# Tile 0's output product moved to two other PSUM banks and partly into its attention; second norm after the first head's choice

**Profiler page.** One profiled execution on the slowest core, in us unless ns is written; L12 is line 12 of the kernel. 1 busy time (PEld: TensorE's weight loads), 2 busy tenths in 40 slices (PEclk: granted clock), 3 DMA queues, 4 the chain that ended last, 5 costly groups with the idle time before them and its releaser, 6 DMA issues.

```text
span 988.0 us, 13730 instructions
## 1 busy us (share of the span) xinstructions
PE 722.6 (73%) x4153; PEld 358.9 (36%) x4153; DVE 691.0 (70%) x1734; ACT 400.2 (41%) x1150; POOL 617.0 (62%) x593
## 2 busy tenths in 40 slices
PE   7989977756887879876459775867686588665444
PEld 3557545412444546544113332323132244221101
DVE  3644938987697644899977698999964355677442
ACT  1252234232665661333334434653456343243322
POOL 0200675777677775476778766767767556767770
PEclk9999998778999999998878979778777789786555
DMA  9963799999999999999999999999999999999996
GB/s 355 290 241 107 276 412 413 409 413 408 411 409 387 393 411 402 390 389 374 356 385 390 407 407 407 407 403 406 409 403 407 413 414 419 410 409 410 405 409 253
DMA packets 122636, 375.96 MB, mean 381 GB/s; under 512 B 16251, under 2 KB 40915, under 8 KB 118724
## 3 DMA queue, kind: packets, MB, share of 16 engines
q0 software_dynamic: 83568, 303.44, 78.0%
q1 hardware_dynamic: 38660, 71.44, 19.7%
q10 hardware_dynamic: 336, 0.22, 0.1%
HBM read 372.86 MB, written 2.50 MB: 380 GB/s over the span
## 4 chain that ended last, share of the span: by engine, by line
DVE 26%; DMA 21%; PE 21%; POOL 18%; issue 8%; SPq 3%; ACT 2%; POOLq 0%; DVEq 0%
PE bank L483 14%; DMA rows<-in_peer_v,eid 11%; POOL rows L2211 8%; DVE rows L1618 6%; PE acc L483 5%; POOL rows L2229 5%; DMA rows<-in_peer_u,eid 4%; DMA more_u<-in_peer_u,eid 2%; DVE ql_t L1957 2%; SPq L2300 2%; DVE small L1956 2%; DMA z<-in_cache_kv 2%; PE bank L486 2%; DVE more_u L1618 1%; POOL x L2229 1%
## 5 line engine op out<-in xcount | busy, mean ns | idle before, releaser
L483 PE MATMUL acc<-rows,spread 128*64 128x512 f32 (+1 forms) x1124 | 331.6, 708 | 142.6 <-DMA rows<-in_peer_v,eid 114.2
L2211 POOL DMA_INDIRECT rows<-in_peer_v,eid x254 | 270.0, 1063 | 101.7 <-issue 70.7
L2229 POOL DMA_INDIRECT rows<-in_peer_u,eid x184 | 193.4, 1051 | 81.2 <-issue 49.3
L483 PEld LDWEIGHTS acc<-rows,spread 128*64 128x64 f32 (+1 forms) x1124 | 84.0, 156 | 312.2 <-issue 237.6
L1618 DVE CUSTOM_DVE_ANT_0 rows<-rows,xr_odd 128x1024 f32<-128x1024 f32 x95 | 116.1, 1222 | 36.6 <-DMA rows<-in_peer_u,eid 35.9
L1618 DVE CUSTOM_DVE_ANT_0 rows<-rows,xr_even 128x1024 f32<-128x1024 f32 x89 | 108.4, 1219 | 40.2 <-DMA rows<-in_peer_u,eid 39.3
L1224 ACT ACTIVATE spread<-wide_consts,wts 128x64 f32<-128x64 f32 (+1 forms) x288 | 83.7, 337 | 4.7
L2229 POOL DMA_INDIRECT first_u<-in_peer_u,eid x37 | 39.0, 1054 | 71.7 <-DVE eid L2043 47.3
L483 PE MATMUL acc<-more_v,spread 128*64 128x512 f32 (+1 forms) x140 | 70.4, 696 | 17.9 <-DMA rows<-in_peer_v,eid 11.4
L1215 ACT ACTIVATE gelus<-dots 128x2 f32<-128x2 f32 x144 | 28.6, 199 | 115.7 <-DVE dots L1618 115.2
L1217 ACT ACTIVATE wts<-gelus,gate 128x1 f32<-128x1 f32 x288 | 69.1, 287 | 4.7
(11 more groups left out here) (302 smaller groups left out, 1209.8 us busy)
## 6 DMA issues: line engine op xcount, KB each, us to landing
wring<-in_w_pq SPq DMA_DIRECT2D x8, 1024.0 KB, 9.6
wring<-in_cache_ckv SPq DMA_DIRECT2D x40, 128.0 KB
rows<-in_w_in SPq DMA_DIRECT2D x2, 2048.0 KB, 14.9
wring<-in_w_pq SPq DMA_DIRECT2D x2, 2048.0 KB
wring<-in_w_out SPq DMA_DIRECT2D x4, 1024.0 KB, 11.0
z<-in_w_pq SPq DMA_DIRECT2D x4, 1024.0 KB, 8.3
wring<-in_cache_kv SPq DMA_DIRECT2D x32, 128.0 KB, 14.0
rows<-in_peer_v,eid POOLq DMA_INDIRECT x254, 12.6
```

The lines of the kernel that those rows point to most:

```text
L483: return T.matmul(o, lhsT=l, rhs=r, start=start, stop=stop, skip_group_check=True)
L2211: nc.gpsimd.indirect_dma_start(out=v_ring[V_PLACE[n]], out_offset=None, in_=inp["peer_v"], in_offset=bass.IndirectOffsetOnAxis(ap=eid[t][: ...
L2229: nc.gpsimd.indirect_dma_start(out=u_ring[U_PLACE[n]], out_offset=None, in_=inp["peer_u"], in_offset=bass.IndirectOffsetOnAxis(ap=eid[t][: ...
```

**Timings so far.**

- time, median of 3 runs: 991.99 us (989.71 to 993.39)
- time of the profiled execution: 989.9 us
- its span: 988.0 us
- PE / DVE / POOL / ACT busy: 73% / 70% / 62% / 41%
- DMA, mean: 381 GB/s, 375.96 MB
- chain that ended last, by engine: DVE 26%, DMA 21%, PE 21%, POOL 18%, issue 8%

**Computes.**

```python
mix = jnp.concatenate([mla_prompt(q_lat, q_rope, c_kv, k_rope, w_uv[l]),
                       dsa_prompt(q_b, k_b, v_b, q_i, k_i, w_i, rel_bias)], axis=-1)
hp = hp + mix @ w_out[l]
hp = peer_block(hp, g_ffn[l], w_pq[l], peer_keys[l], peer_u[l], peer_v[l])
...
def peer_ffn(x, w_pq, sub_keys, u_emb, v_emb):     # x = rmsnorm(h, g_ffn)
    ...
        q = (xc @ w_pq).reshape(c, PEER_HEADS, 2, PEER_HALF)
        s = jnp.einsum('chpd,hpkd->chpk', q, sub_keys).astype(jnp.float32)
        sv, si = lax.top_k(s, PEER_TOPK)
        ...
        cv, ci = lax.top_k(cand, PEER_TOPK)
        eid = jnp.take_along_axis(cid, ci, axis=-1)
        gate = jax.nn.softmax(cv, axis=-1)
        act = jax.nn.gelu(jnp.einsum('chkd,cd->chk', u_emb[eid], xc), approximate=False)
        return jnp.einsum('chk,chkd->cd', (gate * act.astype(jnp.float32)).astype(xc.dtype), v_emb[eid])
```

**Change tried.** Tile 0's output product no longer takes banks of the ring: its two halves stand in the two banks of `xr_even`, with two semaphores of their own (`first_wo_done` for the product, `first_x_added` for the addition to x). The first four of eight terms of each half are placed between the steps of the attention, in place of some of the steps of tile 1's projection, which go behind the first head's queries. ScalarE takes the exponentials of a group before it copies the turned probabilities of the group before it, and VectorE adds both masks first. The queries of the first head are multiplied in the order of the halves of x, the second half first; the second half of x is turned before the output product's last two terms. The norm of the tokens (with g_ffn, now loaded to `more_v`) and their layout over the partitions (`replicate`, to `xr_even` and `xr_odd`) come after the first head's choice, ahead of the second head's; GpSimd's first gather of `peer_v` waits for that norm.

```diff
...
             def first_turn(c):
-                read_done(pe, ("wo", c, 0))
+                pe.wait_ge(first_x_added, 2 - c)
                 b = take(pe, ("x2", 0, c))
                 for j in range(4):
                     k = 4 * c + j
...
                 logits(*steps[0])
                 if t == 0:
-                    next_tiles_z(0, 1, 2)
                     logits(*steps[1])
-                    next_tiles_z(0, 2, 5)
+                    next_tiles_z(0, 1, 4)
                     probs(0, *steps[0])
                     logits(*steps[2])
+                    probs(1, *steps[1])
                     attend(0, *steps[0])
-                    next_tiles_z(0, 5, 6)
-                    probs(1, *steps[1])
                     logits(*steps[3])
                     attend(1, *steps[1])
+                    read_done(pe, ("om", 0))
+                    pe.wait_ge(loose_in, 16 * 4)
+                    first_wo_product(1, 0, 2)
                     probs(2, *steps[2])
+                    first_wo_product(0, 0, 2)
                     attend(2, *steps[2])
-                    for g in range(2):
-                        read_done(pe, ("om", g))
-                    pe.wait_ge(loose_in, 16 * 4)
-                    first_wo_product(1, 0, 4)
                     probs(3, *steps[3])
-                    first_wo_product(0, 0, 2)
+                    read_done(pe, ("om", 1))
+                    first_wo_product(1, 2, 4)
                     attend(3, *steps[3])
                     first_wo_product(0, 2, 4)
+                    read_done(pe, ("od", 0, 0))
                     read_done(pe, ("od", 0, 1))
                     return
                 for n in range(2 * HG[t] + 1):
...
             def first_wo_product(c, first, end):
-                b = banks[turn["wo", c, 0] % NRING] if first else take(pe, ("wo", c, 0))
-                if c == 0:
+                b = xr_even[:, 512 * c:512 * c + 512]
+                if c == 0 and first == 0:
                     pe.wait_ge(out_0_in, 16 * 4)
                 for k in range(first, end):
                     if c == 0:
                         for h in range(2):
                             i = mm(b[:, CW * h:CW * h + CW], mix_t[0][:, k, :], quarter(OUT_0, h, k), k + h == 0, k == 7)
                     else:
-                        i = mm(b[:, :], mix_t[0][:, k, :], loose[k // 2][:, 512 * (k % 2):512 * (k % 2) + 512], k == 0, k == 7)
+                        i = mm(b, mix_t[0][:, k, :], loose[k // 2][:, 512 * (k % 2):512 * (k % 2) + 512], k == 0, k == 7)
                 if end == 8:
-                    full(i, ("wo", c, 0))
+                    i.then_inc(first_wo_done, 1)
             def wo_product(c, t):
...
                 pe.wait_ge(keys_in, 16)
                 def queries(h, b, first, end):
-                    for q, k in [(q, k) for q in range(2) for k in range(8)][first:end]:
-                        i = mm(b[:, q * 128:(q + 1) * 128], first_pq[h][:, k, q * 128:(q + 1) * 128], xt[0][:, k, :], k == 0, k == 7)
+                    order = [(q, k) for ks in (range(4, 8), range(4)) for q in range(2) for k in ks]
+                    for n, (q, k) in [*enumerate(order)][first:end]:
+                        i = mm(b[:, q * 128:(q + 1) * 128], first_pq[h][:, k, q * 128:(q + 1) * 128], xt[0][:, k, :], n == 0, k == 3)
                     return i
                 def scores(h, part):
...
                         i = mm(b[:, q * 128:(q + 1) * 128], qp_t[0][:, 2 * h + q, :], keys_t[:, 2 * h + q, :])
                     full(i, ("sc", part, 0))
-                full(queries(0, take(pe, ("pq", "a", 0)), 0, 16), ("pq", "a", 0))
+                read_done(pe, ("x2", 0, 1))
+                b = take(pe, ("pq", "a", 0))
+                queries(0, b, 0, 4)
+                first_turn(0)
+                queries(0, b, 4, 8)
+                read_done(pe, ("x2", 0, 0))
+                full(queries(0, b, 8, 16), ("pq", "a", 0))
                 second = take(pe, ("pq", "b", 0))
                 queries(1, second, 0, 3)
                 scores(0, "a")
                 full(queries(1, second, 3, 16), ("pq", "b", 0))
-                next_tiles_z(1, 1, 2)
+                next_tiles_z(0, 4, 5)
                 scores(1, "b")
             def query_product(c, t):
...
                             full(mm(b[:, :], one_row, g_ffn_row[:, 512 * half:512 * half + 512]), ("g", t, half))
                     share(W_IN)
                 if t == 0:
-                    for c in (1, 0):
-                        first_wo_product(c, 4, 8)
+                    first_wo_product(1, 4, 8)
+                    first_wo_product(0, 4, 6)
                     first_turn(1)
-                    next_tiles_z(0, 6, 7)
-                    first_turn(0)
-                    next_tiles_z(1, 0, 1)
-                    read_done(pe, ("x2", 0, 0))
+                    first_wo_product(0, 6, 8)
                 else:
                     experts.closer(4)
                     for half in range(2):
                         read_done(pe, ("g", t, half))
                     transpose_x(t, "x2")
                     share(W_IN)
-                read_done(pe, ("x2", t, 1))
+                if t:
+                    read_done(pe, ("x2", t, 1))
                 for c in range(4):
                     if t == 0 and c == 0:
                         first_query_product()
                         for q in range(4):
                             z_product_of_sample(q)
-                            next_tiles_z(q, (7, 2, 0, 0)[q], 8)
+                            next_tiles_z(q, (5, 0, 0, 0)[q], 8)
                     else:
                         query_product(c, t)
                     if t == 1 or t == 2 and c % 2:
...
                     copy(("vv",), v_up, b[:, :])
                     A.activation(small[:, 14:15], eps, ACT.Exp)
                     exps(0, *steps[0])
+                    exps(1, *steps[1])
                     turned(0, *steps[0])
-                    exps(1, *steps[1])
+                    turned(1, *steps[1])
                     act.wait_ge(bias_row_out, 16 * 3)
                     outputs(*steps[0])
-                    turned(1, *steps[1])
                     exps(2, *steps[2])
                     outputs(*steps[1])
+                    exps(3, *steps[3])
                     turned(2, *steps[2])
-                    exps(3, *steps[3])
                     outputs(*steps[2])
                     turned(3, *steps[3])
                     outputs(*steps[3])
...
                 square_ready.send(mean_square(h, DM, 4, o), ("h", t))
                 root_ready.wait(dve, ("h", t))
                 link(V, V.reciprocal(a, a))
-                if t == 0:
-                    dve.wait_ge(g_first_in, 16)
-                    link(V, norm(h, first_u[:, :], o, 4))
                 for c in range(2 if t else 0):
                     b, half = ready(dve, ("g", t, c)), slice(512 * c, 512 * c + 512)
                     drained(norm(h[:, half], b[0:n, :], o[:, half], 4), ("g", t, c))
...
                     read_done(dve, ("z", 3, 0))
                     first_ready.send(copies(0), "qb")
                     add_mask(0)
+                    add_mask(1)
                     logits(0, *steps[0])
-                    add_mask(1)
                     logits(1, *steps[1])
                     normalised(0)
                     normalised(1)
...
                     dve.wait_ge(y_out, 16)
                 for c in (0, 1) if t else (1, 0):
                     share(W_IN)
-                    b = ready(dve, ("wo", c, t))
+                    if t:
+                        b = ready(dve, ("wo", c, t))
+                    else:
+                        dve.wait_ge(first_wo_done, 2 - c)
+                        b = xr_even[:, 512 * c:512 * c + 512]
                     for q in range(4 if t == 2 else 1):
                         w = 128 if t == 2 else 512
                         h = x[t][0:n, c * 512 + q * w:c * 512 + (q + 1) * w]
                         i = V.tensor_tensor(h, h, b[32 * q:32 * q + n, 0:w], ALU.add)
-                    drained(i, ("wo", c, t))
+                    if t:
+                        drained(i, ("wo", c, t))
+                    else:
+                        i.then_inc(first_x_added, 1)
                     share(W_IN)
-                for c in range(2):
+                for c in range(2 if t else 0):
                     read_done(dve, ("wo", c, t))
+                if t == 0:
+                    dve.wait_ge(first_x_added, 2)
                 if t == 0:
                     dve.wait_ge(consts_in, CONSTS_IN)
                     b = ready(dve, ("x2", 0, 0))
...
                         best_keys(t, 2 * c, 2, ("sc", c, t))
                         choose(t, c + 1, lambda: experts.advance(CHOOSE))
                     else:
-                        replicate(0, [1])
                         best_keys(t, 0, 1, ("sc", "a", 0))
                         ready(dve, ("pq", "b", 0))
```

(15 more changed lines are left out.)

**After the run.** New time over old: 0.9928, so faster.

| | before | after |
|---|---|---|
| time, median | 992.06 us (6 runs, 989.71 to 995.02) | 984.34 us (6 runs, 983.41 to 987.28) |
| ratio of the times | | 0.9928, 95% interval 0.9909 to 0.9947 |
| profiled execution: time, span | 989.9, 988.0 us | 984.96, 982.7 us |
| first gather | 101.98 us | 97.04 us |
| last gather of `peer_u` | 957.00 us | 952.27 us |

The change made the kernel 0.72% faster. The busy time by stretch answers the earlier trace rows: stretch, length; PE, PEld, DVE, ACT, POOL; granted clock, DMA share, GB/s.

A forecast was written before the change was run, and what follows sets the result against it. DMA engines, full from 126 us to near the end, bound the kernel, their stream started by the first gather. Terms of 2.5, 0.9 and 2 us sum to 5.4, 4.8 kept: 987.2 us, range 984.0 to 991.0.

The forecast's parts named there:

- the one for more than 0.5% faster: Whole kernel: faster by over 0.5%, chance 0.46; within 0.5% had 0.48, slower 0.06.
- The path: Tile 0's start: TensorE's attention, output product, queries, scores and choice set the first gather; its gain reaches the end nearly whole.
- The sum: Tile 0's start: all gains together bring the first gather 5.4 us earlier, from 101.98 to near 96.6 us.
- the product's terms in the gaps: TensorE, 60 to 80 us: output product terms fill about 2.5 us of 2.84 us of gaps.
- a projection step that moves behind the queries: TensorE, ahead of the output product: one projection step moves behind the queries, about 0.9 us.
- hiding the turning of x: TensorE, behind the output product: half the queries hide the turning of x's other half, estimated at 2 us.
- The norm and the longer layout on VectorE: Between first choice and second head: norm 1.28 us, two more copies 1.39 us; dot products only about 2.5 us earlier.
- the prediction's way to 994 us: Gathers: buffers free too late, GpSimd stalls on `z1_done` and the dots; start's gain lost with 2 us more; no separate chance.
- 4.8 of 5.4 us: End of kernel: of the first gather's 5.4 us gain, 4.8 us is kept in the time.

**Why the prediction was right.**

The forecast was 987.2 us in a range of 984.0 to 991.0 us; the time was 984.34 us, 7.7 us under the 992.06 of the kernel before (ratio 0.9928, 0.9909 to 0.9947). The way was right, and the time lies 0.34 us inside the end of the range: of the chances, the one for more than 0.5% faster came true, which had 0.46 against 0.48 for no more than that. The main cause is the start of the stream of gathers: tile 0's first gather came at 97.04 us instead of 101.98, and from 103 to 965 us the DMA engines are at 0.99 to 1.04 of their time, with none to win or lose. With the whole change kept and this gather alone held back by 6.06 us, the span was 5.3 us longer.

**The path was the right one.** The prediction said that TensorE's chain from the attention to the first head's scores sets the first gather, and that this gather sets the end. The test: with the whole change kept and only the first gather held back to 103.10 us, the kernel took 990.14 us, ratio 0.9982 (0.9960 to 1.0004). Over all ten traces the span less the time of the first gather is 884.3 to 886.0 us, while the first gather itself lies anywhere between 97.0 and 105.6. The second column is the start of `bank<-w_uv_sb,ckv_t`, a product on TensorE ahead of which its order is the same in all the kernels:

| kernel | same product, us | first gather, us | span, us | span less first gather, us |
|---|---|---|---|---|
| changed | 52.05 | 97.04 | 982.7 | 885.7 |
| changed, norm ahead of the first choice | 52.76 | 97.65 | 981.9 | 884.3 |
| changed, queries whole | 53.41 | 98.63 | 983.4 | 884.8 |
| changed, attention as before, gap filled | 53.37 | 100.56 | 986.4 | 885.8 |
| changed, attention as before | 53.26, 52.66 | 101.95, 102.76 | 987.4, 988.5 | 885.5, 885.7 |
| before | 52.28, 53.00 | 101.98, 105.58 | 988.0, 990.6 | 886.0, 885.0 |
| before, gap filled | 52.42 | 102.10 | 988.1 | 886.0 |
| changed, first gather held back | 52.48 | 103.10 | 988.0 | 884.9 |

Executions differ by up to 1.4 us ahead of anything that the change touches, and each kernel has one trace or two; so a start that moves by less is read from the second column on. For the change it is 44.99 us instead of 49.70, 4.71 of the 4.94 us.

From 126 to 151 us the stream moves 413 GB/s at a DMA share of 1.02. The Trainium skill's page "DMA: Bandwidth & Descriptors", in its section "Where 436 GB/s comes from", puts the ceiling of the ports at 435 GB/s; this trace is 5% below it. The same section lets about 358 GB/s bind loads from HBM, which it works out as half of what a stack gives two cores; this kernel runs on one core, its trace exceeds that, and the measurement decides.

**The sum was right within half a microsecond.** Forecast were 5.4 us for the first gather: 2.5 for the product's terms in the gaps, 0.9 for a projection step that moves behind the queries, and 2.0 for hiding the turning of x. Measured were 4.94. The product ended 2.85 us earlier (82.39 us against 85.24), not 3.4. TensorE stood idle for 0.98 us of the gaps, because the weights of the other half landed only at 66.9 us; in other traces of the same attention order this wait was 0.25 us or missing, so it differs from execution to execution. The change took two projection steps out of the attention and not one; the time of the other became a wait of 0.73 us for VectorE. From the product's end to the first scores 2.08 us were won (5.04 us against 7.12). Nearly all of this is the turning: with the queries whole and both halves turned behind the product, but no projection step between them, this stretch took 6.96 us.

**What was added cost nothing.** The norm and the longer layout on VectorE were forecast to leave the dot products only 2.5 us earlier, and they were 2.2 us earlier. The gathers that wait for them, and those that wait for the projection, still followed each other after about 0.3 us of issue, so the prediction's way to 994 us, a stalled GpSimd, did not come. With the norm ahead of the choice again the ratio was 0.9927 (0.9901 to 0.9954), so its place makes no difference that shows in the time. For the start it has a use that the prediction did not count: with the norm back ahead of the choice, it stood in the way of the earlier scores, and from the first scores to the first gather it took 10.75 us instead of 9.61.

**What the sum left out is how executions differ.** The prediction kept 4.8 of 5.4 us, a loss for which no row spoke. What the first gather gained did reach the end: the last gather was 4.73 us earlier, the span 5.3 us shorter, and the profiled execution 4.94 us shorter (984.96 us against 989.9). But the medians differ by 7.7 us; by the ratio's interval the gain is 5.3 to 9.0. The profiled execution of the kernel before lies 2.2 us under its median, that of the changed kernel 0.6 us above: the prediction took a gain read from one short execution off a median. A part of the rest was seen and not forecast. In the kernel before, TensorE stands idle in the attention for 1.73 us, waiting for VectorE at 67.34 us, and this gap can cost it its full clock. One trace of it shows 1.00 throughout and the first gather at 101.98 us; a second shows 0.51 from 68 to 72 us and 0.63 from 72 to 76, and the first gather at 105.58, of which 2.88 us came behind the gap. The change fills this gap with the output product's first terms, and none of the four traces with the changed attention shows less than 1.00 from 60 to 84 us. With TensorE's old order in the attention put back into the changed kernel, and the gap with it, the clock fell in both traces; two unused matmuls in the gap went with a clock of 1.00, a first gather 2.2 us earlier and a median of 988.01 us instead of 990.32. Counted from the second column of the table, the lower clock cost the first gather 1.5 to 2.9 us in three of the four traces with the gap.

The Trainium skill has such a case in "TensorE: Matmul & The Clock Gate", in the section "HAM oscillation — how this bites in real kernels": a matmul kernel falls back to the half clock behind each wait for a DMA, and its next matmuls run at it. These traces agree that a wait can do this, with a granted clock of 0.50 and 0.51 behind it. They differ in that the page's waits are longer than these of 1.73 to 1.75 us, and that the clock did not fall in every execution: the kernel before was busy 2.27 of 4 us ahead of the stretch that kept the clock, and 2.33 of 4 us ahead of the one that lost it.

**What stays open** is how much of the difference between 5.3 and 7.7 us the clock explains. In the kernel before, two unused matmuls in the same gap gave a ratio of 0.9992 (0.9978 to 1.0005), which is compatible with nothing and with 2.2 us. The rest may be spread between executions, which reach from 989.71 to 995.02 us before the change and from 983.41 to 987.28 after it; no trace was taken of the long ones.

**What to carry to other kernels.**

Where the DMA engines are full from one moment to the end, read that moment off the trace and follow its chain backwards; each microsecond won there is, within the 1.7 us by which these traces scatter, one microsecond of the kernel, and work that only moves around behind it (here a norm of 1.28 us) is free as long as the gathers still find their buffers and their ids. Gaps of TensorE on such a chain are worth filling twice over: with work that would else stand behind them, and because an idle stretch can cost the clock of the work that follows (here 1.5 to 2.9 us in three of four traces). One trace shows one execution. Compare its time with the median before you take a gain off that median, and count from a point ahead of the change; where the clock can fall in some executions, a second trace of the same kernel is worth more than a finer sum.

**What the runs showed of the hardware that was not expected.**

- The clock can fall behind short pauses, and not in every execution. All four traces of kernels with the gap in the attention unfilled show 1.7 to 1.9 us of idle time between 64 and 68 us, the longest single wait 1.75 us. The kernel before then kept 1.00 in one and fell to 0.51 in the other; the changed kernel with TensorE's old attention order fell in both, to 0.57 and 0.50 from 68 to 72 us. The six traces of the kernels with something in the gap (the product's terms or unused matmuls) stayed at 1.00 from 60 to 84 us.
- Two matmuls of 512 columns (1.98 us together) whose results nobody uses made the changed kernel with TensorE's old attention order 2.3 us faster: 988.01 us (9 runs, 986.24 to 990.00) against 990.32 (10 runs, 987.98 to 991.59) on the same chip. In the kernel before they made no difference clear of noise (990.17 us against 991.24).
